# Hybrid sparse and band attention, two layers on 8 cores: slots 6 and 7 projected first, index queries between the key units, score pieces beside the last key unit

## The chip, the cores and the metric

The kernel runs on the 8 cores of one Trainium2 chip, each core with its own share of the tokens and no exchange between them. The metric is the device time in microseconds (us) of the slowest core; a kernel is run several times, and the median counts. The engines of a core are TensorE (PE, matmuls), VectorE (DVE), ScalarE (ACT), GpSimd (POOL) and SyncE (SP), which issues most DMAs. Each works off its own list of instructions in order, and waits on semaphores that the others raise.

## The reference

Two layers over 1024 prompt tokens and 64 sample tokens with 512 cached ones, width 1024, all in float32. Layer 0 normalizes the tokens, projects them to nine sets of columns, and runs two attentions: A chooses the 256 best keys of each query by an index score, B is a band of 8 chunks on the left with a bias by distance. Layer 1 has a narrower band, C, with sinks. A dense SwiGLU follows each layer. What the change touches is layer 0's projection and its index score:

```python
xp = rmsnorm(hp, norm_mix[layer])
aq, ak, av, iq, ik, iw, bq, bk, bv = split_cols(xn @ w_in, EVEN_SIZES)
iq = rope(heads(iq, IDX_HEADS, IDX_DIM), pos)
ik = rope(rmsnorm(ik, i_kn)[:, :, None, :], pos)[:, :, 0, :]
rel = jax.nn.relu(jnp.einsum('btnd,bsd->btns', iq, ik))
score = jnp.einsum('btns,btn->bts', rel, iw)
sel_score, sel = lax.top_k(score, topk)
```

## The kernel before

A core owns one tile of 128 tokens and sees up to seven tiles to the left of it: 8 slots of 128 tokens, with OWN = 7 its own tile and HALO = 6 the one before, whose outputs it computes too. The slots come in four pairs of 256 tokens (1 MB each). Every product is made of three: a float32 operand is split into a high part (ACT, `split_hi` for weights, L394, `first_hi` for tokens, L907) and a low part (POOL and DVE, `split_lo` and `split_lo_rest`, L418 and L425; DVE, `first_lo`, L1316, for tokens), and PE adds high by high, low by high and high by low (L671 to L673). Weights come in 1 MB chunks through a ring of 4 buffers (`load_chunk`, L371), raw, high and low; chunk i lies in buffer i % 4, and its high part may be written when PE has done with chunk i - 4 (`chunk_used`, L377). A group of weight columns has two chunks, one for each half of the 8 steps of k. For a chunk that is `shared` (L409), POOL makes the low parts of 5/8 of the columns in four parts and DVE those of the other 3/8; POOL makes all of others. In front of a group's first product PE waits for both (`wait_split`, L429).

Layer 0's projection (`project` of each engine) goes by units, one group of columns and one slot: `UNITS[0]` (L65) is ikv (index key, key, value; slots 0 to 7), iq (index query; 7, 6), bk and bv (slots 2 to 7), bq and aq (7, 6). For each unit PE runs 24 matmuls, ACT squares the columns (`squares`, L934), DVE sums them (`sums`, L1395), POOL makes the root (`rstd`, L1199) and the rotary tables (`tables`, L1176), DVE scales and rotates (`finish`, L1405, one unit behind), and PE transposes it two units behind (`turn`, L626), after which ACT (`turned_out`) or DVE (`blend`, L1474, for slots 2 to 5) copies it out. Chunks for later groups are split on a group's last unit (`split_in_projection`, L435).

The norm of the tokens is not applied ahead. Per pair ACT squares all columns (`first_squares`, L915), DVE folds the two halves together (`first_acc`, L1323), and PE sums over columns by a product with ones behind the even unit of the pair (`token_sums`, L618); DVE and POOL make mean, root and factors of it (`token_mean`, `token_rstd`, `token_factors`).

The index score is 32 pieces: a product of 64 rows for one tile, one index head and up to 512 keys (`piece`, L643), two behind each step of k in units 12 and 13, which ACT passes through a relu and DVE adds, weighted, to `score` (`weigh`, L1528). Two pieces that follow each other use different halves of the array's rows. The top-k is then a search by bits: a list of items for DVE (`SEARCH`, L118; the halo tile's first, 114 items, and then the rest for the own tile, 31 items) and one for ACT (`OWN_SEARCH`, L137, 26 items, the upper half of the own tile's search). How many items an engine does behind which unit stands in `ITEMS_AFTER` and `OWN_AFTER`, behind each step of attention in `ITEMS_PER_STEP` and `OWN_PER_STEP`. In the 8 B steps DVE's items are capped at the halo tile's end:

```python
topk_items(min(ITEMS_PER_STEP, HALO_ITEMS - items[0]) if n < plan.first[2] else ITEMS_PER_STEP)
```

Attention of layer 0 has 8 steps of B, 4 of A for the halo tile and 4 of A for the own tile; a step is PE's logits (L746), DVE's mask (L1631), ACT's exponentials (L1066), PE's transposes (L774), ACT's copies (L1082) and PE's product with the values (L791). For B, POOL adds bias and mask ahead (`add_bias`, L1241).

The order of the inputs on SP's queue:

```python
load_x(0)
load_chunk(sp, 0)
load_chunk(sp, 1)
load_x(1)
for dst, src in CONSTS:
    sp.dma_start(dst, src).then_inc(const_in, 16)
load_x(2)
```

Behind them come the caches of A, `load_x(3)`, chunks 2 to 5, the mask of A, and the rest. ACT starts with pair 0, chunks 0 and 1, the squares of pair 0, pair 1, the squares of pair 1 and pair 2, and then enters the units.

## Time and profile before

| | us |
|---|---|
| median of 3 runs (800.69 to 801.24) | 800.72 |
| the profiled execution | 800.21 |
| its span, slowest core (0) | 798.4 |
| spans of the 8 cores | 783.9 to 798.4 |
| PE busy | 710.7 (89%) |
| DVE busy | 509.6 (64%) |
| POOL busy | 495.4 (62%) |
| ACT busy | 413.0 (52%) |

The profile is that of core 0, the slowest. Times in it are us from the start of the span. A busy PE is not PE at its peak, since matmuls are pipelined and their ends are modelled. L12 is line 12 of the kernel before.

### The profile page before, as it was taken

What the parts mean: (1) busy time and instruction counts of PE and PEld (TensorE: products, weight loads), DVE (VectorE), ACT (ScalarE), POOL (GpSimd) and SP (SyncE); (2) the same over time, 40 slices, a digit from 0 to 9 for tenths busy, and PEclk for the clock granted to TensorE, in tenths of its full rate; (3) what the DMA queues carried; (4) which work ended last, traced back from release to release, by engine and by line L of the source; (5) the groups of instructions that cost most, each with busy time, mean ns of one, the idle gap of its engine ahead of it and who ended that gap; (6) DMA issues with size and microseconds to landing.
All of it is one profiled execution on the core that took longest, in us unless ns stands there. A gap on an engine that the chain in (4) does not pass through costs nothing.

```text
span 798.4 us, 12117 instructions; the slowest of 8 cores (783.9 to 798.4 us)
## 1 busy us (share of the span) xinstructions
PE 710.7 (89%) x4402; PEld 603.5 (76%) x4402; DVE 509.6 (64%) x1032; ACT 413.0 (52%) x688; POOL 495.4 (62%) x508
## 2 busy tenths in 40 slices
PE   1986999999889599899999999989665979999998
PEld 1985646887566367688888888877444979999998
DVE  3774487998967932866666645563654468778642
ACT  5633355774789554545344344451675344555442
POOL 3578512537854600778888788776334277889884
PEclk9999999999899899999999999997776778889999
DMA  8934800027011100655544445653112055656582
GB/s 228 292 116 144 294 1 1 27 73 251 1 53 55 53 2 22 219 188 176 206 170 167 146 147 185 216 191 112 41 66 105 7 198 210 219 211 215 189 237 80
DMA packets 21627, 110.09 MB, mean 138 GB/s; under 512 B 2880, under 2 KB 5184, under 8 KB 12480
## 3 DMA queue, kind: packets, MB, share of 16 engines
q1 hardware_dynamic: 19552, 107.68, 40.6%
q10 hardware_dynamic: 2016, 1.64, 0.6%
q8 instruction: 35, 0.57, 0.3%
q14 instruction: 24, 0.20, 0.1%
HBM read 107.02 MB, written 2.29 MB: 137 GB/s over the span
## 4 chain that ended last, share of the span: by engine, by line
PE 72%; ACT 8%; DVE 7%; issue 3%; POOL 2%; DVEq 0%; POOLq 0%; ACTq 0%
PE bank L822 14%; PE s_banks L822 13%; PE bank L823 6%; PE s_banks L823 6%; PE s_banks L671 4%; PE s_banks L672 4%; PE s_banks L673 4%; PE s_banks L746 3%; PE bank L791 3%; ACT w_hi L401 3%; PE bank L774 2%; PE bank L650 2%; PE s_banks L821 2%; ACT PT L1082 1%; PE bank L821 1%
## 5 line engine op out<-in xcount | busy, mean ns | idle before, releaser
L406 POOL TENSOR_TENSOR w_lo<-raw,w_hi 128x320 fp32r<-128x320 f32 (+5 forms) x328 | 364.3, 1139 | 163.8 <-ACT w_hi L401 163.0
L401 ACT ACTIVATE w_hi<-raw 128x2048 fp32r<-128x2048 f32 (+3 forms) x102 | 175.4, 1719 | 171.7 <-PE s_banks L821 75.6
L822 PE MATMUL s_banks<-xg_hl,w_hi 128*128 128x512 f32 (+1 forms) x420 | 138.7, 387 | 9.3 <-DVE x L1666 9.3
L406 DVE TENSOR_TENSOR w_lo<-raw,w_hi 128x768 fp32r<-128x768 f32 (+5 forms) x92 | 108.3, 1177 | 57.7 <-ACT w_hi L401 57.7
L823 PE MATMUL s_banks<-xg_hl,w_lo 128*128 128x256 f32 (+1 forms) x420 | 111.8, 266 | 0.0
L822 PE MATMUL bank<-h_hl,w_hi 128*128 128x512 f32 (+1 forms) x336 | 103.7, 373 | 0.0
L822 PEld LDWEIGHTS s_banks<-xg_hl,w_hi 128*128 128x128 f32 x420 | 84.5, 201 | 18.1 <-issue 9.8
L671 PE MATMUL s_banks<-w_hi,act_hi 128*128 128x512 f32 (+1 forms) x192 | 75.3, 392 | 22.3 <-POOL w_lo L406 22.3
L823 PE MATMUL bank<-h_hl,w_lo 128*128 128x256 f32 (+1 forms) x336 | 87.0, 259 | 0.0
L823 PEld LDWEIGHTS s_banks<-xg_hl,w_lo 128*128 128x128 f32 x420 | 85.3, 203 | 1.2
L672 PE MATMUL s_banks<-w_hi,act_lo 128*128 128x512 f32 (+1 forms) x192 | 71.7, 373 | 0.0
L673 PE MATMUL s_banks<-w_lo,act_hi 128*128 128x512 f32 (+1 forms) x192 | 71.6, 373 | 0.0
L822 PEld LDWEIGHTS bank<-h_hl,w_hi 128*128 128x128 f32 x336 | 63.3, 188 | 7.4
L671 PEld LDWEIGHTS s_banks<-w_hi,act_hi 128*128 128x128 f32 x192 | 38.0, 198 | 37.5 <-issue 27.8
L823 PEld LDWEIGHTS bank<-h_hl,w_lo 128*128 128x128 f32 x336 | 64.0, 190 | 0.4
L822 PE MATMUL bank<-xg_hl,w_hi 128*128 128x512 f32 (+1 forms) x196 | 63.7, 383 | 0.0
L823 PE MATMUL bank<-xg_hl,w_lo 128*128 128x256 f32 (+1 forms) x196 | 51.6, 264 | 0.0
L1210 POOL TENSOR_SCALAR head_rstd<-head_ss,tok_eps 128x8 f32<-128x8 f32 (+2 forms) x24 | 8.1, 336 | 65.2 <-DVE head_ss L1402 64.5
L1365 DVE TENSOR_SCALAR_CACHE_REDUCE flags<-score,ranking 128x896 bf16<-128x896 int16 (+2 forms) x40 | 46.9, 1171 | 1.3
L1082 ACT ACTIVATE PT<-bank 128x512 f32<-128x512 f32 (+1 forms) x72 | 34.0, 541 | 18.5 <-PE bank L774 18.2
L822 PEld LDWEIGHTS bank<-xg_hl,w_hi 128*128 128x128 f32 x196 | 38.7, 197 | 3.9
L673 PEld LDWEIGHTS s_banks<-w_lo,act_hi 128*128 128x128 f32 x192 | 37.4, 195 | 5.4
(207 smaller groups left out, 1483.3 us busy)
## 6 DMA issues: line engine op xcount, KB each, us to landing
raw<-in_w SPq DMA_DIRECT2D x66, 1024.0 KB, 6.0
raw<-in_w SPq DMA_DIRECT2D x32, 704.0 KB, 4.8
x_stage<-in_x_slots SPq DMA_DIRECT2D x8, 512.0 KB, 8.5
raw<-in_w SPq DMA_DIRECT2D x2, 656.0 KB, 10.8
consts<-in_consts SPq DMA_DIRECT2D x1, 1033.5 KB, 13.9
bias<-in_bias SPq DMA_DIRECT2D x1, 1028.0 KB, 6.8
score<-in_a_mask SPq DMA_DIRECT2D x1, 1024.0 KB, 6.0
kT_b<-in_cache_b_kT SPq DMA_DIRECT2D x1, 1024.0 KB, 10.6
```

The costliest lines, as they stand in the source:

```text
L401: act.activation(w_hi[i % RING][:, 0:w], raw[i % RING][:, 0:w], ACT.Copy).then_inc(hi_made, 1)
L406: return eng.tensor_tensor(w_lo[i % RING][:, c0:c1], raw[i % RING][:, c0:c1], w_hi[i % RING][:, c0:c1].bitcast(F32), ALU.subtract)
L671: pe.matmul(out, x_hi(k), hi, start=(k == 0), stop=False)
L672: pe.matmul(out, x_lo(k), hi, start=False, stop=False)
L673: mm = pe.matmul(out, x_hi(k), lo, start=False, stop=(k == KT - 1))
L746: mm = pe.matmul(dst[:, c:c + w], query(job, pair, r), keys(job, pair, r, c // P, w), start=True, stop=True)
L791: mm = pe.matmul(bank(6)[64 * half:64 * half + 64, P * place_:P * place_ + q], values(job, pair, half, b), PT[:, c:c + q], start=(b == 0), ...
L821: return pe.matmul(out[:, 0:2 * n], hi, x_hl[:, :, 0:n], start=False, stop=True)
L822: pe.matmul(out[:, 0:2 * n], hi, x_hl[:, :, 0:n], start=first, stop=False)
L823: return pe.matmul(out[:, 0:n], lo, x_hl[:, 0, 0:n], start=False, stop=False)
L1082: act.activation(dst, src, ACT.Copy).then_inc(s.pt_out, 1)
L1365: ins = dve.tensor_scalar(flags, src, b_, None, ALU.is_ge, ALU.add, accum_out=at_least[:, ts])
```

## The change

The units of layer 0 begin with ikv 6 and 7, then iq 7 and 6, then ikv 0 to 5; the rest keeps its order. Pair 3 (slots 6 and 7) is loaded first (`PAIR_ORDER`). Chunks 2 and 3 (iq) are loaded ahead of the third pair and split by ACT before the units, and their low parts are shared by POOL and DVE in units 0 and 1. The score pieces move from units 12 and 13 to units 10 and 12, the first sixteen with keys 0 to 511 of both tiles and the second with the other keys, and the numbers of search items behind the units are set anew. The squares are folded into their own first half, without a tile of their own, and the squares of the second to fourth pair move to units 0, 5 and 7 of ACT. Index queries move to the place that the folded squares had.

```diff
@@ -62,7 +62,9 @@
 
-UNITS = [[(g, s) for g, x in enumerate(EVEN_GROUPS) for s in unit_slots(0, x[0])],
+PAIR_ORDER = [3, 0, 1, 2]
+KEYS_FIRST = [(0, HALO), (0, OWN), (1, OWN), (1, HALO)] + [(0, s) for s in range(HALO)]
+UNITS = [KEYS_FIRST + [(g, s) for g, x in enumerate(EVEN_GROUPS) if g > 1 for s in unit_slots(0, x[0])],
          [(0, OWN), (0, HALO), (1, OWN), (2, OWN), (1, HALO), (2, HALO)]]
@@ -70,6 +72,11 @@
     return min(u for u, x in enumerate(UNITS[layer]) if x[0] == g)
+
+
+def pair_number(s):
+
+    return PAIR_ORDER.index(s // 2)
 
@@ -98,15 +105,15 @@
 
-PIECES = [(t, h + (g ^ swap), 512 * g, min(512, P * (TILE_SLOT[t] + 1) - 512 * g)) for t in range(2) for swap in range(2)
-          for h in range(0, 8, 2) for g in range(2)]
-FIRST_PIECE_UNIT = 12
+PIECES = [(t, h + ((t + swap) % 2), 0, 512) for h in range(0, 8, 2) for swap in range(2) for t in range(2)]
+PIECES += [(t, h, 512, P * (TILE_SLOT[t] + 1) - 512) for t in range(2) for h in range(8)]
+PIECE_UNITS = (last_unit(0, 0) + 1, last_unit(0, 0) + 3)
 
...
 def pieces_in(u, k=None):
-    n = 16 * (u - FIRST_PIECE_UNIT)
-    if not 0 <= n < len(PIECES):
+    if u not in PIECE_UNITS:
         return range(0)
+    n = 16 * PIECE_UNITS.index(u)
     return range(n, n + 16) if k is None else range(n + 2 * k, n + 2 * k + 2)
@@ -131,12 +138,12 @@
 SEARCH += [("take_over", 0, None)] + bits_of(0, False, range(OWN_LATE - 1, -1, -1)) + finals_of(0)
-ITEMS_AFTER = {12: 4, 13: 4, 14: 6, 15: 3, **{u: 10 for u in range(16, 22)}, 22: 3, 23: 3, 24: 3}
+ITEMS_AFTER = {12: 8, 13: 5, 14: 5, 15: 5, **{u: 10 for u in range(16, 22)}, 22: 3, 23: 3, 24: 3}
 ITEMS_PER_STEP = 5
...
 OWN_SEARCH += [("count", False, b) for b in range(15, OWN_LATE - 1, -1)]
-OWN_AFTER = {13: 1, 14: 1, 15: 1, **{u: 2 for u in range(16, 22)}, 22: 3}
+OWN_AFTER = {13: 2, 14: 1, 15: 1, **{u: 3 - u % 2 for u in range(16, 22)}, 22: 2}
 OWN_PER_STEP = 1
@@ -249,11 +256,10 @@
         x_sq = z("x_sq", [P, KT, 2 * P], 84)
-        x_acc = z("x_acc", [P, KT // 2, 2 * P], 102)
 
...
         p_out = z("p_out", [P, 3, 512], 106)
-        kT_b, iqT, ikT = z("kT_b", [P, 4, B_SLOTS, P], 64), z("iqT", [P, 2, 4, P], 76), z("ikT", [P, SLOTS * P], 80)
+        kT_b, iqT, ikT = z("kT_b", [P, 4, B_SLOTS, P], 64), z("iqT", [P, 2, 4, P], 102), z("ikT", [P, SLOTS * P], 80)
         score = z("score", [P, 2, SLOTS * P], 84)
@@ -380,7 +386,8 @@
                 if half == 0:
-                    eng.wait_ge(half_used, l * len(GROUPS[0]) + g + 1)
+                    before = sum(1 for n in range(len(GROUPS[l])) if last_unit(l, n) < last_unit(l, g))
+                    eng.wait_ge(half_used, l * len(GROUPS[0]) + before + 1)
                 else:
@@ -408,7 +415,7 @@
 
-            return i < 2 or 4 <= i < 8 or i >= UP[0]
+            return i < 8 or i >= UP[0]
 
@@ -435,8 +442,11 @@
             g = UNITS[layer][u][0]
+            last = u == last_unit(layer, g) and (layer or g != 1)
+            if layer == 0 and u == last_unit(0, 0) + 2:
+                g, last = 1, True
             i = PROJ[layer] + 2 * g + RING + (0 if before else 1)
-            if u == last_unit(layer, g) and i < OUT[layer]:
+            if last and i < OUT[layer]:
                 split(eng, i)
@@ -561,7 +571,8 @@
                     k = slice(4 * i, 4 * i + 4)
-                    sp.dma_start(x_stage[c % 2][:, k, :], a["x_slots"][c][:, k, :]).then_inc(stage_in[c % 2][i], 16)
+                    src = a["x_slots"][PAIR_ORDER[c]][:, k, :]
+                    sp.dma_start(x_stage[c % 2][:, k, :], src).then_inc(stage_in[c % 2][i], 16)
 
@@ -570,23 +581,23 @@
                 sp.dma_start(dst, src).then_inc(const_in, 16)
+            load_chunk(sp, 2)
+            load_chunk(sp, 3)
             load_x(2)
...
             load_x(3)
-            load_chunk(sp, 2)
-            load_chunk(sp, 3)
             load_chunk(sp, 4)
             load_chunk(sp, 5)
-            sp.wait_ge(tok_acc, 4)
+            sp.wait_ge(tok_sum, 4)
             sp.dma_start(score[:], a["a_mask"]).then_inc(mask_in, 16)
...
             sp.dma_start(kT_b[:, :, 0:4, :], a["cache_b_kT"]).then_inc(bk_cache_in, 16)
-            sp.wait_ge(unit_mm, 2)
+            sp.wait_ge(unit_mm, UNITS[0].index((0, 1)) + 1)
             sp.dma_start(v_b[:, 0:4, :], a["cache_b_v"]).then_inc(bv_cache_in, 16)
@@ -642,8 +653,8 @@
                 t, h, c, w = PIECES[i]
-                if i == 0:
-                    pe.wait_ge(tr_out, count_units(turned, 0, last_unit(0, 1)))
+                if i % 16 == 0:
+                    pe.wait_ge(tr_out, count_units(turned, 0, PIECE_UNITS[i // 16] - 3))
                 if i >= 3:
@@ -661,7 +672,7 @@
                         if layer == 0 and g == 0 and s % 2 == 0:
-                            pe.wait_ge(x_lo_made, KT * (s // 2) + k + 1)
+                            pe.wait_ge(x_lo_made, KT * pair_number(s) + k + 1)
                         if layer and u == 0:
@@ -679,11 +690,11 @@
                     if layer == 0 and g == 0 and s % 2 == 0:
-                        c = s // 2
+                        c = pair_number(s)
                         pe.wait_ge(tok_acc, c + 1)
...
                             pe.wait_ge(tok_mean, 1)
-                        token_sums([[x_acc[:, k, P * i:P * i + P] for k in range(KT // 2)] for i in range(2)],
+                        token_sums([[x_sq[:, k, P * i:P * i + P] for k in range(KT // 2)] for i in range(2)],
                                    token_bank(c))
@@ -909,12 +920,12 @@
                         act.wait_ge(stage_in[c % 2][k // 4], 16 * (c // 2 + 1))
-                    act.activation(act_hi[c][:, k, :], x_stage[c % 2][:, k, :], ACT.Copy,
+                    act.activation(act_hi[PAIR_ORDER[c]][:, k, :], x_stage[c % 2][:, k, :], ACT.Copy,
                                    scale=norm_gain[:, 0, k:k + 1]).then_inc(x_hi_made, 1)
...
                 if c:
-                    act.wait_ge(tok_acc, c)
+                    act.wait_ge(tok_sum, c)
                 act.activation(x_sq[:], x_stage[c % 2][:], ACT.Square).then_inc(x_sq_made, 1)
@@ -939,7 +950,7 @@
                     c = tok_col(layer, s)
-                    act.wait_ge(tok_made, 3 * (4 * layer + (0 if layer else s // 2) + 1))
+                    act.wait_ge(tok_made, 3 * (4 * layer + (0 if layer else pair_number(s)) + 1))
                     dst = v_c[:, s - 5, :] if layer else v_a[:, s, :]
@@ -1017,19 +1028,17 @@
                             if i == 0:
-                                act.wait_ge(unit_mm, 2)
+                                act.wait_ge(unit_mm, UNITS[0].index((0, 1)) + 1)
                             if i >= 4:
...
                     store(layer, u - 2)
-                    if layer == 0 and u == 2:
-                        first_hi(3)
                     if layer == 0 and u in (1, 3):
-                        first_squares(2 + u // 2)
-                    if layer == 0 and u in (3, 4):
-                        split_hi(act, u - 1)
+                        first_hi(2 + u // 2)
+                    if layer == 0 and u in (0, 5, 7):
+                        first_squares(1 + u // 3)
                     if u >= 2:
@@ -1153,8 +1162,8 @@
             first_hi(1)
-            first_squares(1)
-            first_hi(2)
+            split_hi(act, 2)
+            split_hi(act, 3)
             for layer, n in ((0, N0), (1, N1)):
@@ -1204,7 +1213,7 @@
                         pool.wait_ge(unit_read, UBASE[l] + v + 1)
-                    pool.wait_ge(tok_made, 3 * (4 * layer + (0 if layer else s // 2) + 1))
+                    pool.wait_ge(tok_made, 3 * (4 * layer + (0 if layer else pair_number(s)) + 1))
                     pool.wait_ge(unit_ss, n)
@@ -1218,19 +1227,15 @@
                 for u in range(len(UNITS[layer])):
-                    if layer == 0 and u % 2 == 0 and u < SLOTS:
-                        token_rstd(u // 2, u)
+                    if layer == 0 and UNITS[0][u][0] == 0 and UNITS[0][u][1] % 2 == 0:
+                        token_rstd(pair_number(UNITS[0][u][1]), UNITS[0][u][1])
                     if u:
...
                     rstd(layer, u)
-                    if layer == 0 and 4 <= u < 8:
-                        i, half = divmod(u, 2)
-                        w = CHUNKS[i] // 2
-                        ins = lo_part(pool, i, w * half, w * half + w)
-                        if half:
-                            ins.then_inc(lo_made, 1)
+                    if layer == 0 and u < 2:
+                        split_lo(pool, 2 + u)
                     if u + 1 < len(UNITS[layer]):
@@ -1246,7 +1251,7 @@
                         m, head, far = 2 * n + h, 2 * i + h, 640 - NB + 1
-                        if m == 1:
+                        if m == 0:
                             pool.wait_ge(piece_mm, len(PIECES))
@@ -1316,16 +1321,15 @@
                     dve.wait_ge(x_hi_made, KT * c + k + 1)
-                    dve.scalar_tensor_tensor(act_lo[c][:, k, :], x_stage[c % 2][:, k, :], norm_gain[:, 0, k:k + 1],
-                                             act_hi[c][:, k, :].bitcast(F32), ALU.mult,
+                    hi, lo = [x_[PAIR_ORDER[c]][:, k, :] for x_ in (act_hi, act_lo)]
+                    dve.scalar_tensor_tensor(lo, x_stage[c % 2][:, k, :], norm_gain[:, 0, k:k + 1], hi.bitcast(F32), ALU.mult,
                                              ALU.subtract).then_inc(x_lo_made, 1)
...
                 dve.wait_ge(x_sq_made, c + 1)
-                if c:
-                    dve.wait_ge(tok_sum, c)
-                dve.tensor_tensor(x_acc[:], x_sq[:, 0:KT // 2, :], x_sq[:, KT // 2:KT, :], ALU.add).then_inc(tok_acc, 1)
+                half = x_sq[:, 0:KT // 2, :]
+                dve.tensor_tensor(half, half, x_sq[:, KT // 2:KT, :], ALU.add).then_inc(tok_acc, 1)
 
@@ -1532,7 +1536,7 @@
                 if i >= 2:
-                    dve.wait_ge(piece_add, i - 1)
+                    dve.wait_ge(piece_add, i if PIECES[i - 1][0::2] == (t, c) else i - 1)
                 dve.scalar_tensor_tensor(sc, relu_o[:, i % 4, 0:w], idx_w[:, t, h:h + 1], sc, ALU.mult,
@@ -1550,29 +1554,32 @@
                 for u in range(n_units):
-                    opens_pair = layer == 0 and u % 2 == 0 and u < SLOTS
+                    opens_pair = layer == 0 and UNITS[0][u][0] == 0 and UNITS[0][u][1] % 2 == 0
                     if opens_pair:
-                        token_mean(u // 2, token_bank(u // 2), u)
-                        if u == 0:
-                            first_acc(1)
+                        s = UNITS[0][u][1]
+                        pair = pair_number(s)
+                        token_mean(pair, token_bank(pair), s)
                     early = u and (opens_pair or u == n_units - 1 or layer == 0 and len(pieces_in(u)))
...
                     if opens_pair:
-                        token_factors(u // 2, u)
-                    if layer == 0:
+                        token_factors(pair, s)
+                    if layer == 0 and u in PIECE_UNITS:
+                        split_lo_rest(dve, RING + u - last_unit(0, 0))
                         for i in pieces_in(u):
...
                         finish(layer, u - 1)
-                    if layer == 0 and u in (1, 3):
-                        first_lo(2 + u // 2)
+                    if layer == 0 and u < 2:
+                        split_lo_rest(dve, 2 + u)
                     if layer == 0 and u in (2, 4):
-                        first_acc(1 + u // 2)
+                        first_lo(1 + u // 2)
+                    if layer == 0 and u in (1, 5, 7):
+                        first_acc(1 + u // 3)
                     if layer and u in (1, 2):
                         split_lo_rest(dve, PROJ[1] + 3 + u)
-                    if layer == 0 and last_unit(0, 0) <= u < last_unit(0, 0) + 4:
+                    if layer == 0 and u in (last_unit(0, 0), last_unit(0, 0) + 2):
                         split_lo_rest(dve, RING + u - last_unit(0, 0))
```

## Rows read from the trace of the kernel before

**Rows 1.** Windows of two stretches: busy us and instructions of each engine, clock, DMA.

```profile
126.00:195.00 69.00, 69.00 (x319) 56.86 (x316) 62.30 (x137) 46.39 (x84) 34.84 (x35) 1.00 0.31 100
...
262.00:278.00 16.00, 6.29 (x53) 4.23 (x53) 15.44 (x25) 6.77 (x13) 10.37 (x9) 0.83 0.18 66
```

**Rows 2.** Timeline of PE, head: start us, us, instruction, idle before with its releaser.

```profile
29.00 0.31 PE L673 MATMUL s_banks<-w_lo,act_hi 128*128 128x328 f32 x1
...
51.02 0.44 PE L637 MATMUL s_banks<-consts,p_out 128*64 128x128 f32 x4 [2.03 <-DVE kT_a L1486]
...
55.16 1.84 PE L622 MATMUL bank<-ones,x_acc 128*128 128x1 f32 x16
...
62.70 0.44 PE L637 MATMUL s_banks<-consts,p_out 128*64 128x128 f32 x4 [1.48 <-DVE kT_a L1486]
...
71.34 0.80 PE L671 MATMUL s_banks<-w_hi,act_hi 128*128 128x512 f32 x1 [5.17 <-POOL w_lo L406]
...
74.48 0.40 PE L672 MATMUL s_banks<-w_hi,act_lo 128*128 128x512 f32 x1
...
82.30 0.48 PE L671 MATMUL s_banks<-w_hi,act_hi 128*128 128x512 f32 x1
```

**Rows 3.** Windows: the DMA rate (last column, GB/s) from 15 to 25 us.

```profile
15.00:25.00 10.00, 7.85 (x37) 7.58 (x37) 7.56 (x13) 7.30 (x11) 7.13 (x9) 1.00 0.90 268
```

**Rows 4.** Timeline of POOL and ACT up to the factor of unit 0.

```profile
21.31 0.81 POOL L1193 TENSOR_TENSOR cos_g<-consts 128x192 f32<-128x192 f32 x1 [0.73 <-DMA ranking<-in_column_gain]
...
28.87 0.35 ACT L944 ACTIVATE v_a<-s_banks,tok_rstd 128x128 f32<-128x128 f32 x1
...
30.43 0.85 POOL L1213 TENSOR_TENSOR head_rstd<-head_rstd,neg_half 128x3 f32<-128x3 f32 x1
```

**Rows 5.** Groups by shape, head (ACT to 130 us): count, busy us, mean ns.

```profile
L406 POOL TENSOR_TENSOR w_lo<-raw,w_hi 128x320 fp32r<-128x320 f32 x16 | 14.1, 919 | 1.9 <-ACT w_hi L401 1.9
...
L406 POOL TENSOR_TENSOR w_lo<-raw,w_hi 128x205 fp32r<-128x205 f32 x8 | 7.0, 902 | 12.8 <-ACT w_hi L401 12.8
...
L1319 DVE SCALAR_TENSOR_TENSOR act_lo<-x_stage,norm_gain,act_hi 128x256 fp32r<-128x256 f32 x32 | 16.2, 576 | 6.9 <-ACT act_hi L912 6.9
...
L1328 DVE TENSOR_TENSOR x_acc<-x_sq 128x1024 f32<-128x1024 f32 x4 | 5.0, 1245 | 0.8 <-ACT x_sq L918 0.8
...
L406 DVE TENSOR_TENSOR w_lo<-raw,w_hi 128x768 fp32r<-128x768 f32 x4 | 4.4, 1092 | 2.5 <-ACT w_hi L401 2.5
...
L1449 DVE TENSOR_TENSOR s_banks<-s_banks,head_rstd 128x192 f32<-128x192 f32 x8 | 2.9, 356 | 2.8 <-POOL head_rstd L1213 2.8
...
L1536 DVE SCALAR_TENSOR_TENSOR score<-relu_o,idx_w,score 128x512 f32<-128x512 f32 x3 | 2.1, 749 | 0.1
...
L401 ACT ACTIVATE w_hi<-raw 128x2048 fp32r<-128x2048 f32 x6 | 11.5, 1922 | 2.4 <-PE s_banks L673 2.4
```

**Rows 6.** Timeline of DVE: first and last of five instructions that finish an iq unit.

```profile
75.83 0.76 DVE L1451 TENSOR_SCALAR s_banks<-s_banks,tok_rstd 128x512 f32<-128x512 f32 x1 [3.73 <-PE s_banks L673]
...
78.02 0.69 DVE L1472 TENSOR_TENSOR p_out<-p_out,bank 128x512 f32<-128x512 f32 x1
```

**Rows 7.** Timeline of PE: score pieces of two following steps of k.

```profile
95.15 1.13 PE L650 MATMUL bank<-ikT,iqT 64*128 64x512 f32 x4
...
97.10 1.13 PE L650 MATMUL bank<-ikT,iqT 64*128 64x512 f32 x4
```

**Rows 8.** Timelines of PE, ACT, DVE in the B steps of the first attention.

```profile
226.84 1.36 PE L746 MATMUL s_banks<-kT_b,qT_b 64*128 64x512 f32 x8
...
244.31 2.78 PE L746 MATMUL s_banks<-kT_a,qT_a 64*128 64x512 f32 x8 [1.33 <-DVE neg_max L1631]
...
229.61 1.16 ACT L991 ACTIVATE own_flags<-score,ranking 128x1024 uint8<-128x1024 f32 x1
...
231.42 1.34 ACT L1082 ACTIVATE PT<-bank 128x512 f32<-128x512 f32 x3
...
235.70 0.82 DVE L1631 CUSTOM_DVE_ANT_0 L<-s_banks,added 128x640 f32<-128x640 f32 x1 [0.88 <-POOL added L1260]
```

## The prediction, made before the changed kernel was run

> **What bounds the kernel now.** I read the windows first, to see which stretches TensorE (PE) fills, then PE's timeline in the head of the program, then the other engines there, and last the steps of the first attention. PE is the pole: in 126 to 195 us it is busy for 69.00 of 69.00 us, and it is busy for under half of 262 to 278, where VectorE (DVE) alone works off the top-k search of the core's own tile [rows 1]. So in the projection only PE's holes are worth anything. There are three before the first bk unit at 82.30: 2.0 us ending at 51.02, 1.5 ending at 62.70 (both wait for DVE's blends), and 5.2 ending at 71.34, where the second half of the index query (iq) weights waits for GpSimd's (POOL) split [rows 2]. After the last the clock is at 1.2 GHz: from 71.34 to 74.48 stand 7 matmuls, 0.45 each, where one at 2.4 GHz takes 0.23; 7 x 0.22 = 1.5 us lost [rows 2]. What the change can get back here is 2.0 + 1.5 + 5.2 + 1.5 = 10.2 us. In the first attention ScalarE (ACT) puts a count of the own search into each B step: one began at 229.61, and the copy behind it at 231.42, 1.8 us later [rows 8].
>
> **The change part by part.** The order of units becomes ikv 6, 7, iq 7, 6, ikv 0 to 5, bk, and so on. PE's work stays the same; I lay its holes out anew.
>
> *Start of iq.* ikv 7 ends at 29.15, as now (its last matmul starts at 29.00, the next unit's first 0.15 later) [rows 2], for pair 3 takes the place of pair 0 in the load order. Then PE needs chunk 2 split. Its two chunks queue on SP behind the constants, which have landed at 21.3 (POOL's first table waits for them) [rows 4]. At the 268 GB/s of 15 to 25 us [rows 3] 1.05 MB takes 3.9, so they land near 25.2 and 29.1. ACT splits both before its first squares: 29.1 + 1.9 [rows 5] = 31.0. From ACT's first step for unit 0 to the end of POOL's power it now takes 28.87 to 31.28, 2.4 us [rows 4], so POOL is free at 33.4. It then does 5/8 of chunk 2 in four parts of 0.92 [rows 5]: 3.7, ready at 37.1. DVE's 3/8 takes 1.1 [rows 5] and lies beside it. PE waits **8.0** where it ran ikv 2 before. Bounds: squares where they are now give 31.28 + 3.7 = 35.0, a wait of 5.9; a landing 1.5 later gives 9.5. I take 8.0, as the load rate is the row nearest.
>
> After that wait, longer than the one that ended at 71.34, I take the same loss of clock, **1.5** (none to 1.5 more). Chunk 3: POOL goes on with two tables (0.8 each, as at 21.31), the factor of unit 1 (1.2) and four parts (3.7) [rows 4, 5]: 43.6. PE's first half, 7 matmuls of 0.45 and 5 of 0.23 as from 71.34 on, takes 4.3 and ends at 41.4: **2.2** of waiting (0.5 to 3).
>
> *Squares folded in place.* The addition costs what it cost, 1.2 [rows 5]; but squares of pair c now wait until PE has summed pair c-1, and stand at units 0, 5 and 7. The tight one is the third pair. When PE has summed unit 4's tokens, DVE, which waits in order for that, has 0.1 of mean, iq's finish of 2.9 (75.83 to 78.71) [rows 6], some 1.6 of factors, ACT's squares and sums, 8 low parts of 4.05 together, a second sum 0.35, a finish of five instructions near 0.3 = 1.5, and the fold 1.2 [rows 5]: 11.7. PE meanwhile has two units with their turns, 2 x 4.14 (51.02 to 55.16) [rows 2] = 8.3. Then it waits **3.3** for that fold (0 if ACT's part overlaps more, 4.5 if DVE is slowed). The fourth pair has no low parts in front and passes.
>
> *ikv to bk.* Before, the two iq units stood between; now bk follows the last ikv unit, and bk's chunk 4 lies in the ring buffer of chunk 0, which that unit still reads. ACT may split it from half of the last unit on; POOL splits after the factor of that unit: squares and sums 0.9, factor 1.2, parts 3.7 [rows 4, 5], 5.8 behind the unit, less PE's turn of 0.45: **5.4** (5.0 to 6). Score pieces do not fill this, as each follows the matmuls that wait. Chunk 5's split lies under the pieces: nothing, or 0.6 without them. The clock again **1.5**.
>
> *Pieces.* The same 32 products, two per step of k, and PE needs 1.95 for such a step (95.15 to 97.10), 1.13 of it for the pair [rows 7]. The eight products of 384 columns used to be paired with one of 512; now they pair with each other, so four pairs take 384/512 of 1.13: 4 x 0.28 = **-1.1** (0 to -1.1). In the second sixteen every addition on DVE now waits for the one ahead of it; two of 0.75 [rows 5] are 1.5, under PE's 1.95: nothing, or 0.1 of queueing per add, 1.6, if the waits cost that.
>
> *Search.* DVE does 92 items before attention, not 86. But in the B steps the halo search is capped at its own end, reached a step earlier now, and then DVE idles as now; the own tile's tail in 262 to 278 [rows 1] keeps its items: nothing (a scan moved a step forward may cost 1.9). ACT does 21 counts before attention, not 18, so steps 5 to 7 have none: 3 x 1.8 = 5.4 at most. The three PE steps from 226.84 to 244.31 hold them [rows 8], but DVE's mask of step 7 at 235.70 waits for POOL's addition [rows 8], which this does not hasten. Ends 0 and 5.4; I take the middle, **-2.7**, as POOL's row stands between the items.
>
> *Queues.* SP: chunks 2 and 3 now stand ahead of the third pair (landing near 33, needed at 62) and the caches; the mask waits for PE's fourth token sum (near 81; before, for DVE's fourth fold), with chunks 6 to 8 and the B caches behind it; the first piece is near 93, bk's cache later still. 1 MB takes 3.9: nothing, and if that cover went, 4 us.
>
> At the start, beside a busy DVE, eight POOL parts of 205 columns took 0.90 each, as long as 320 columns later (0.92) [rows 5], so POOL's price may hang on what DVE does. The Trainium skill (SBUF — State Buffer, Who interferes with whom) says that a DVE instruction with two SBUF inputs locks GpSimd's reads out for its whole length. By it DVE's share would stand whole in POOL's chain, 3 x 1.1 = 3.3 more, 811.9 in all; the sum keeps the row of 320.
>
> Sum: 8.0 + 1.5 + 2.2 + 3.3 + 5.4 + 1.5 - 10.2 - 1.1 - 2.7 = **+7.9**. The profiled execution took 800.21 (span 798.4, 1.8 around it): 808.1. It lies 0.5 under the median of the runs, 800.72, so I forecast **808.6**.
>
> **The rivals.** *Faster: the B steps gain all.* Place: the three steps of [rows 8]; price 5.4. It decides once the head costs under 3.8. The head's low ends (5.9, 1.5, 0.5, 0, 5.0, 1.5, less 10.2 and 1.1) give +3.1, so 800.7 + 3.1 - 5.4 = 798.4. For it: ACT is in PE's way at 231.42; against: POOL at 235.70. *Same: the head at its low ends, the middle of the B steps*: 800.7 + 3.1 - 2.7 = 801.1. It needs the loads to land at 26 or so and DVE's fold in time. *Slower still: POOL beside DVE.* If the twelve exposed parts go at the rate of the 205-column row, 0.90 x 320/205 = 1.41 for 0.92, they cost 12 x 0.49 = 5.9: 814.5. The row of 205 columns speaks for it; that DVE and POOL mostly take turns in the new head speaks against. The Trainium skill's rule (SBUF — State Buffer, Who interferes with whom) is of this kind, and the rows bear it out so far as 205 columns took the time of 320. That the change does not do what it says: the pieces do come earlier, but by the cap the search ends no earlier; that is in the forecast.
>
> **How the numbers follow.** Forecast 0.63, all-gained 0.13, head at its low ends 0.12, POOL slowed 0.12. The range 800.0 to 813.5 leaves out the first rival and the far half of the last. A measurement here can tell about 0.2%, 1.6 us, from no change: under 799.1 is faster (0.13), up to 802.3 the same (0.12), above it slower (0.63 + 0.12 = 0.75).
>
> **What would show it.** Right: PE's timeline has a hole of 6 to 9 us ending near 37 at the first iq unit, released by POOL's w_lo; one of about 3 before the token sums of the third pair, released by DVE's fold; one over 5 before the first bk unit, again w_lo; matmuls at 0.43 behind the first and the last; the first bk unit near 92 for 82.30; no ACT counts in the last three B steps, which take 2 to 3 less. Wrong: iq running on at 29, bk right behind the last ikv unit, or the three B steps shorter by over 5.

## The result and the profile after

The changed kernel took 1.0218 times the time of the kernel before, 95% interval 1.0166 to 1.0269: by 800.70, the median of before in those runs, 818.2 (814.0 to 822.2). The ratios here and below leave out only the executions that a low granted clock slowed most, and some cores of the others still ran at 0.90 to 0.92, so that beside a ratio, or in place of one where too few executions are left, the median span of all cores at a mean granted clock of 0.925 or more is to be read (the changed kernel in these runs: 806.6). The profiled execution, 811.23 with a span of 809.4 on core 1, is the shortest. Up to the start of the output projection it is 327.45 for 307.77 on core 0 of before, 19.7 later; behind it, it took 482.0, where core 0 of before, at a granted clock of 0.81 from 652 to 710 us, took 490.7 (core 2 of before 481.7), so that 8.7 of the loss are not to be seen in its span. I forecast 808.6, and 813.5 as the upper end.

TensorE (PE) first, the rows that answer to [rows 2] and [rows 7]. Timeline of PE on core 1 of the changed kernel: start us, us, instruction, idle time before it with its releaser.

```profile
37.30 0.79 PE L682 MATMUL s_banks<-w_hi,act_hi 128*128 128x512 f32 x1 [8.56 <-POOL w_lo L413]
44.18 0.50 PE L682 MATMUL s_banks<-w_hi,act_hi 128*128 128x512 f32 x1 [1.39 <-POOL w_lo L413]
...
70.45 3.57 PE L633 MATMUL bank<-ones,x_sq 128*128 128x1 f32 x16 [2.31 <-DVE x_sq L1332]
73.96 0.69 PE L648 MATMUL s_banks<-consts,p_out 128*64 128x128 f32 x4
...
79.47 0.44 PE L648 MATMUL s_banks<-consts,p_out 128*64 128x128 f32 x4
...
96.09 0.77 PE L682 MATMUL s_banks<-w_hi,act_hi 128*128 128x512 f32 x1 [5.79 <-POOL w_lo L413]
97.64 2.08 PE L661 MATMUL bank<-ikT,iqT 64*128 64x512 f32 x4
101.05 1.13 PE L661 MATMUL bank<-ikT,iqT 64*128 64x512 f32 x4
...
123.53 1.13 PE L661 MATMUL bank<-ikT,iqT 64*128 64x512 f32 x4 [2.19 <-DVE kT_a L1490]
126.11 2.08 PE L661 MATMUL bank<-ikT,iqT 64*128 64x512 f32 x4
129.03 1.13 PE L661 MATMUL bank<-ikT,iqT 64*128 64x512 f32 x4
...
209.56 0.73 PE L651 MATMUL s_banks<-consts,p_out 128*128 128x128 f32 x4 [2.16 <-DVE p_out L1449]
...
218.55 1.36 PE L757 MATMUL s_banks<-kT_b,qT_b 64*128 64x512 f32 x8 [0.83 <-ACT qT_b L985]
```

The three waits that I laid out are there, at 37.30, 70.45 and 96.09. The two at 123.53 and 209.56, behind the first bk unit, I had not. And after most of them PE goes on at half speed: the token sums at 70.45 take 3.57 (1.84 in [rows 2]), the products at 97.64 and 126.11 take 2.08 (1.13 in [rows 7]). The windows say the same; PEclk is the last but two of the columns, the granted clock as a share of 2.4 GHz.

```profile
37.30:47.20 9.90, 8.51 (x26) 6.05 (x28) 6.90 (x14) 0.00 (x0) 8.21 (x12) 0.72 0.80 286
70.45:79.50 9.05, 9.04 (x47) 8.50 (x47) 2.19 (x10) 0.45 (x2) 3.91 (x7) 0.64 0.00 0
96.00:114.00 18.00, 17.91 (x60) 7.36 (x60) 10.68 (x15) 7.68 (x15) 3.98 (x4) 0.87 0.77 274
120.00:139.00 19.00, 16.81 (x62) 6.99 (x62) 16.48 (x21) 9.37 (x16) 11.46 (x10) 0.91 0.30 111
139.00:207.40 68.40, 68.40 (x314) 56.24 (x312) 62.59 (x136) 48.34 (x91) 29.89 (x26) 1.00 0.22 71
207.40:218.50 11.10, 8.16 (x33) 6.53 (x32) 9.01 (x18) 4.83 (x7) 8.59 (x12) 0.85 0.47 191
```

From 139.00 to 207.40 PE is full at full clock, as in [rows 1]. All of the loss ahead of the attention lies in the other windows. What made the first wait, ACT and POOL on core 1, against [rows 4]:

```profile
24.99 1.92 ACT L408 ACTIVATE w_hi<-raw 128x2048 fp32r<-128x2048 f32 x1 [5.43 <-DMA raw<-in_w]
28.31 1.91 ACT L408 ACTIVATE w_hi<-raw 128x2048 fp32r<-128x2048 f32 x1 [1.40 <-DMA raw<-in_w]
...
32.40 0.85 POOL L1222 TENSOR_TENSOR head_rstd<-head_rstd,neg_half 128x3 f32<-128x3 f32 x1
33.22 4.03 POOL L413 TENSOR_TENSOR w_lo<-raw,w_hi 128x320 fp32r<-128x320 f32 x4
...
40.61 3.51 POOL L413 TENSOR_TENSOR w_lo<-raw,w_hi 128x320 fp32r<-128x320 f32 x4
```

Chunk 2 landed at 25.0 and its high part was ready at 26.9, but POOL began on the low part only at 33.22, behind unit 0's factor. What made the two new waits, DVE and POOL around unit 12, then ACT and DVE around unit 22:

```profile
121.28 0.68 DVE L1449 TENSOR_TENSOR p_out<-s_banks,head_rstd 128x512 f32<-128x512 f32 x1
122.00 0.95 DVE L413 TENSOR_TENSOR w_lo<-raw,w_hi 128x768 fp32r<-128x768 f32 x1
...
123.14 0.34 DVE L1490 SCALAR_TENSOR_TENSOR kT_a<-s_banks,consts,kT_a 128x128 f32<-128x128 f32 x1
...
123.52 9.59 POOL L413 TENSOR_TENSOR w_lo<-raw,w_hi 128x320 fp32r<-128x320 f32 x8
...
125.94 2.61 DVE L1540 SCALAR_TENSOR_TENSOR score<-relu_o,idx_w,score 128x512 f32<-128x512 f32 x2
...
192.97 1.46 ACT L1018 ACTIVATE score<-score,ranking 128x1024 bf16<-128x1024 int16 x1
201.59 1.15 ACT L1002 ACTIVATE own_flags<-score,ranking 128x1024 uint8<-128x1024 f32 x1 [7.16 <-DVE score L1382]
203.40 0.58 ACT L961 ACTIVATE p_sq<-s_banks 128x512 f32<-128x512 f32 x1
...
207.61 0.58 ACT L961 ACTIVATE p_sq<-s_banks 128x512 f32<-128x512 f32 x1
...
208.83 0.68 DVE L1449 TENSOR_TENSOR p_out<-s_banks,head_rstd 128x512 f32<-128x512 f32 x1
```

The product at 123.53 waits for the turn of unit 9, whose keys DVE blends at 123.14, behind a finish and a part of a split. At unit 21 ACT comes to a count that needs the merged scores and stands 7.16 us for DVE's merge (L1382, which ends at 201.56); the squares of unit 22 are queued behind it and come at 203.40, those of unit 23 behind two counts more at 207.61, and PE's turn of unit 22 waits for the finish that DVE does after them.

In the attention steps, the row for 244.31 of [rows 8] is now

```profile
264.15 2.78 PE L757 MATMUL s_banks<-kT_a,qT_a 64*128 64x512 f32 x8 [1.33 <-DVE neg_max L1638]
```

45.60 after the first B logits, where it was 48.31. What holds the steps now, DVE on core 1:

```profile
255.77 0.82 DVE L1638 CUSTOM_DVE_ANT_0 L<-s_banks,added 128x640 f32<-128x640 f32 x1 [3.38 <-POOL added L1265]
257.68 0.82 DVE L1638 CUSTOM_DVE_ANT_0 L<-s_banks,added 128x640 f32<-128x640 f32 x1 [1.08 <-POOL added L1265]
```

DVE's mask of the last B step waits for POOL's addition, as the prediction's bound had it, and the second half of PE's first A logits waits for that mask.

### The profile page after: what moved, and what is told of

Same layout as the page of the kernel before. It is cut to its first block, busy times and chain, and to the rows that moved or that the text cites. A ratio compares the mean times of both kernels' runs of the same rounds, so it can differ in the third digit from the quotient of the medians.

```text
span 809.4 us, 12130 instructions; the slowest of 8 cores (803.9 to 809.4 us)
## 1 busy us (share of the span) xinstructions
PE 707.8 (87%) x4402; PEld 596.7 (74%) x4402; DVE 524.1 (65%) x1034; ACT 415.5 (51%) x688; POOL 498.8 (62%) x512
## 4 chain that ended last, share of the span: by engine, by line
PE 65%; DVE 13%; ACT 8%; issue 4%; POOL 2%; DVEq 0%; ACTq 0%; POOLq 0%
PE bank L833 13%; PE s_banks L833 13%; PE bank L834 6%; PE s_banks L834 6%; PE s_banks L757 3%; DVE flags L1369 3%; PE bank L802 3%; ACT w_hi L408 3%; PE s_banks L682 2%; PE bank L785 2%; PE bank L661 2%; PE s_banks L683 2%; PE s_banks L684 2%; PE s_banks L832 2%; ACT PT L1091 1%
## 5 line engine op out<-in xcount | busy, mean ns | idle before, releaser
L413 POOL TENSOR_TENSOR w_lo<-raw,w_hi 128x320 fp32r<-128x320 f32 (+5 forms) x332 | 349.1, 1080 | 152.1 <-ACT w_hi L408 151.6
L413 DVE TENSOR_TENSOR w_lo<-raw,w_hi 128x768 fp32r<-128x768 f32 (+5 forms) x94 | 117.4, 1249 | 52.1 <-ACT w_hi L408 52.0
L833 PE MATMUL s_banks<-xg_hl,w_hi 128*128 128x512 f32 (+1 forms) x420 | 136.1, 380 | 10.8 <-DVE x L1673 10.8
L833 PEld LDWEIGHTS s_banks<-xg_hl,w_hi 128*128 128x128 f32 x420 | 81.7, 194 | 19.8 <-issue 11.3
L834 PEld LDWEIGHTS s_banks<-xg_hl,w_lo 128*128 128x128 f32 x420 | 82.3, 196 | 1.3
L833 PE MATMUL bank<-xg_hl,w_hi 128*128 128x512 f32 (+1 forms) x196 | 61.6, 372 | 0.0
L1305 POOL TENSOR_TENSOR h_hl<-f_h,h_hl 128x256 fp32r<-128x256 f32 (+1 forms) x44 | 45.8, 1043 | 0.0
```

The costliest lines, as they stand in the source:

```text
L413: return eng.tensor_tensor(w_lo[i % RING][:, c0:c1], raw[i % RING][:, c0:c1], w_hi[i % RING][:, c0:c1].bitcast(F32), ALU.subtract)
L833: pe.matmul(out[:, 0:2 * n], hi, x_hl[:, :, 0:n], start=first, stop=False)
L834: return pe.matmul(out[:, 0:n], lo, x_hl[:, 0, 0:n], start=False, stop=False)
L1305: pool.tensor_tensor(h_hl[:, u, 1, 0:n], f_h[:, u % 2, 0:n], h_hl[:, u, 0, 0:n].bitcast(F32), ALU.subtract).then_inc(h_lo_made, 1)
```

## The experiments

Two theories. Mine: the loss is five orders of queues (POOL at chunk 2 and at chunk 4, DVE at the third pair's fold, DVE and POOL at the second sixteen products, ACT at the merged counts), each to be undone by itself. The rival: one late resource or the clock sets the end, and a wait that is removed comes back elsewhere. The table has the median over the 8 cores, from the profile of each run: start of the first bk unit, from there to the first B logits, from there to the output projection; then the ratio to the kernel before with its interval; last the median span described above (the kernel before: 788.3 to 788.6 beside each of these).

| kernel | bk starts | to B logits | to output projection | ratio | span |
|---|---|---|---|---|---|
| before | 81.67 | 113.7 | 111.0 | | 788.3 |
| changed | 94.81 | 122.5 | 109.1 | 1.0218 (1.0166 to 1.0269) | 806.6 |
| changed, again (e11, cores 0 to 3) | 96.4 | 121.3 | 109.2 | | 806.7 |
| e1 counts behind unit 23 | 94.72 | 119.3 | 112.9 | 1.0248 (1.0223 to 1.0274) | 809.2 |
| e2 blend first | 96.19 | 121.2 | 109.5 | 1.0212 (1.0189 to 1.0234) | 806.5 |
| e3 chunks 2, 3 first | 86.45 | 122.6 | 109.3 | 1.0105 (1.0075 to 1.0135) | 797.3 |
| e4 third pair earlier | 91.93 | 122.5 | 109.2 | 1.0190 (1.0149 to 1.0231) | 803.3 |
| e5 chunks 6, 7 later | 95.60 | 118.7 | 110.1 | 1.0185 (1.0137 to 1.0234) | 804.0 |
| e6 18 counts | 97.00 | 118.6 | 109.6 | 1.0296 (1.0145 to 1.0448) | 804.7 |
| e7 e3 + e4 + chunk 4 | 80.41 | 121.8 | 108.7 | 1.0076 (1.0025 to 1.0126) | 793.6 |
| e8 before + counts | 82.06 | 116.3 | 109.9 | 0.9980 (0.9935 to 1.0025) | 787.8 |
| e9 all mends | 81.98 | 116.2 | 110.6 | | 788.4 |
| e10 query on each side | 82.78 | 113.8 | 112.3 | | 789.6 |
| e12 high part earlier | 79.16 | 113.8 | 112.3 | 0.9960 (0.9942 to 0.9977) | 785.9 |

**e1, the merged counts behind unit 23.**

```diff
-OWN_AFTER = {13: 2, 14: 1, 15: 1, **{u: 3 - u % 2 for u in range(16, 22)}, 22: 2}
+OWN_AFTER = {13: 2, 14: 1, 15: 1, **{u: 3 - u % 2 for u in range(16, 21)}, 21: 1, 23: 3}
```

> The three counts of the own search that need the merged scores move from units 21 and 22 to behind unit 23; their number stays 21. Theory (ScalarE stands 7.16 us at unit 21 for VectorE's merge, and the squares of unit 22 queue behind it): TensorE's wait of 2.16 us at 209.56 falls under 0.5 and the slow turn after it goes, attention starts 3 to 4 us earlier (near 215 for 218.55). Rival (VectorE's six further search items alone make it late): the wait stays over 1.5 and attention starts within 1 us of 218.55.

The wait at the turn of unit 22 went, with DVE's items as they were, so ACT's queue made it. But the time did not fall: PE waits 1.84 us for the finish of a last unit at 216.43, in the first B step, and the first A logits come 42.0 behind the B logits on core 0, where it was 39.0. ACT on core 0 shows what stands ahead of it: the three counts and the bias come before unit 24's squares, which come at 209.85.

```profile
206.24 1.15 ACT L1002 ACTIVATE own_flags<-score,ranking 128x1024 uint8<-128x1024 f32 x1
208.04 1.91 ACT L1049 ACTIVATE bias<-bias 128x2056 f32<-128x2056 f32 x1
209.85 0.58 ACT L961 ACTIVATE p_sq<-bank 128x512 f32<-128x512 f32 x1
```

The B logits come 3.2 earlier counted from bk, and all of it is lost behind them (112.9 for 109.1). Behind unit 23 the counts delay squares as they did at units 21 and 22; my expectation missed that.

**e6, the merged counts left to the attention, as before; e8, the changed counts alone in the kernel before.**

```diff
-OWN_AFTER = {13: 2, 14: 1, 15: 1, **{u: 3 - u % 2 for u in range(16, 22)}, 22: 2}
+OWN_AFTER = {13: 2, 14: 1, 15: 1, **{u: 3 - u % 2 for u in range(16, 21)}, 21: 1}
```

> The three counts of the own search that need merged scores are left to the attention steps, as in the kernel before; all else as changed. Theory (those three on ScalarE ahead of the squares of units 22 and 23 cost the wait at 209.56): no wait over 0.5 in units 21 to 25, attention starts 2 to 3.5 us earlier counted from the first bk matmul (120.0 on core 0), and the gain of 2.7 in the three steps before the first A logits is lost, so the first A logits come within 1 us of the changed kernel's, counted the same way. Rival (VectorE's six more search items are late by themselves): a wait of 1 to 2 us stays.

> The kernel before, with the changed kernel's counts of search items on VectorE (13 for 8 up to unit 13, 92 for 86 before attention) and ScalarE (21 for 18) alone. Theory (the counts put ScalarE's first merged count at unit 21 ahead of unit 22's squares): a wait of about 2 us at the turn of unit 22 here too, attention starts 2 to 4 us later than 196.0, and the three steps before the first A logits take 2.7 less: total within 0.2% of before. Rival (the wait needs the later head): no such wait, attention at 196.0 within 0.5, total 2.7 less than before (ratio 0.9966).

In e6 no wait is left in units 21 to 25 and the B logits come 3.9 earlier, for 0.5 lost behind them, not 2.7. A part of the 3.9 is the half clock behind the wait: where the changed kernel kept its clock there (cores 0, 4 and 5, 120.0 to 120.1), e6 is 2.0 earlier on the cores like them (0 and 2, 118.0). In e8 the wait is there with the old head, at the same place; ACT and PE on core 0:

```profile
181.75 1.15 ACT L991 ACTIVATE own_flags<-score,ranking 128x1024 uint8<-128x1024 f32 x1 [7.33 <-DVE score L1378]
...
189.70 0.66 PE L640 MATMUL s_banks<-consts,p_out 128*128 128x128 f32 x4 [1.70 <-DVE p_out L1445]
```

The counts cost 2.6 ahead of the B logits and give 0.4 to 1.2 back behind them (109.9 for 110.3 on cores 1 to 3, 109.9 for 111.0 in the median); the ratio cannot tell that from nothing. The way to the first A logits does get shorter by 2.4 (39.3 for 41.7 in the median), near the 2.7 that I expected, but the A steps behind it take 1.8 more (70.6 for 68.8). In the new order the three counts are a clear loss, 3.9 for 0.5.

**e2 and e5, the second sixteen products.** In e2 DVE's blend of unit 9 goes first at unit 11; e5 has this and splits chunks 6 and 7 from unit 13 on.

```diff
+                    blend_first = layer == 0 and u == PIECE_UNITS[1] - 1
+                    if blend_first:
+                        blend(layer, u - 2)
                     sums(layer, u)
...
-            if layer == 0 and u == last_unit(0, 0) + 2:
+            if layer == 0 and u == last_unit(0, 0) + 4:
                 g, last = 1, True
```

> At unit 11 VectorE's blend of unit 9 goes ahead of its sums, finish and split part. Theory (the second sixteen score products wait at unit 12 for unit 9's keys, which VectorE blends too late): TensorE's wait of 2.19 us at 123.53 goes, the half-speed stretch after it too (one step of k there took 2.9 for 1.95), attention starts 3 to 4 us earlier. Rival (ScalarE's and VectorE's work for the pieces is the limit there): the wait is replaced by waits of the following products on piece additions, and unit 12 ends within 1 us of 139.0 as before.

> Unit 9's blend goes first at unit 11, and chunks 6 and 7 are split from unit 13 on (VectorE's rests at 13 and 14) instead of at unit 11, so that no split stands ahead of or beside the second sixteen score products. Theory (with the blend in time, VectorE's additions hold the products back: they begin behind a finish and a split part and take 1.04 us each beside GpSimd's split, 0.74 without): additions return to 0.75, TensorE's steps of k to 1.95 and 1.74, unit 12 ends 41.5 - 3.5 = 38 us or less after the first bk matmul; attention starts 3 to 4 us earlier counted from there. Rival (ScalarE's rectified copies or the chained additions themselves are the limit): additions stay at 1.0 or the steps of k over 2.0.

e2 took the wait away and gained next to nothing (1.3 to the B logits): its rival was right. DVE on core 0 of e2, and PE there:

```profile
125.18 1.51 DVE L413 TENSOR_TENSOR w_lo<-raw,w_hi 128x768 fp32r<-128x768 f32 x1
126.62 11.40 DVE L1540 SCALAR_TENSOR_TENSOR score<-relu_o,idx_w,score 128x512 f32<-128x512 f32 x11
...
130.67 1.50 PE L661 MATMUL bank<-ikT,iqT 64*128 64x384 f32 x4
132.99 1.62 PE L661 MATMUL bank<-ikT,iqT 64*128 64x384 f32 x4
```

The additions begin at 126.62, behind a split part, and are slow beside POOL's split of chunks 6 and 7; steps of k go from 1.74 to 2.3. In e5, on core 1, with that split out of the way, they begin 3.8 after the blend (5.2 in e2), and the B logits come 3.8 earlier than in the changed kernel:

```profile
123.09 10.88 DVE L1540 SCALAR_TENSOR_TENSOR score<-relu_o,idx_w,score 128x512 f32<-128x512 f32 x14
```

Both rows join additions of 512 and of 384 columns (eight and three in e2, eight and six in e5), so a mean over them, like the 1.04 of my expectation, is no price. Groups by shape give it (count, busy us, mean ns, idle before): the additions of 512 columns in e2 (core 0, 126.6 to 134.4 us) and e5 (core 1, 123.0 to 129.8), then POOL's parts in e2 beside them (127.45 to 133.7) and in the changed kernel alone (core 1, 33.3 to 35.6):

```profile
L1540 DVE SCALAR_TENSOR_TENSOR score<-relu_o,idx_w,score 128x512 f32<-128x512 f32 x6 | 7.2, 1199 | 0.5
L1540 DVE SCALAR_TENSOR_TENSOR score<-relu_o,idx_w,score 128x512 f32<-128x512 f32 x8 | 6.0, 750 | 0.8
...
L413 POOL TENSOR_TENSOR w_lo<-raw,w_hi 128x320 fp32r<-128x320 f32 x5 | 6.4, 1307 | 0.0
L413 POOL TENSOR_TENSOR w_lo<-raw,w_hi 128x320 fp32r<-128x320 f32 x3 | 2.5, 858 | 0.0
```

Two additions of 1.20 with 0.1 in front of each are 2.6, over PE's 1.95 for a step; two of 0.75 are 1.7, under it. In e5 the wait at the turn of unit 22 is still there (1.7), but the granted clock stays at 1.00 behind it on the cores at full clock (all but 4 and 5), so that a part of the 3.8 is what that wait cost in the changed kernel.

The Trainium skill (SBUF — State Buffer, Who interferes with whom) says that a VectorE instruction with two SBUF inputs contends with a GpSimd instruction that reads SBUF. The trace agrees: beside each other the additions go from 0.75 to 1.20 and POOL's parts from 0.86 to 1.31. But neither stands for the whole length of the other, as the prediction's second sum (811.9) had it: one of each alone is 1.61, and side by side POOL does a part each 1.31 and DVE an addition each 1.22 (8.57 for seven).

**e3, e4 and e7, the head.** In e3 POOL splits chunks 2 and 3 ahead of unit 0's factor; in e4 ACT squares the third pair ahead of unit 4's squares and DVE folds it at unit 4; e7 has both, and chunk 4's low part ahead of unit 9's factor.

```diff
-                    rstd(layer, u)
-                    if layer == 0 and u < 2:
-                        split_lo(pool, 2 + u)
+                    if layer == 0 and u == 0:
+                        split_lo(pool, 2)
+                        split_lo(pool, 3)
+                    rstd(layer, u)
...
+                    if layer == 0 and u == 4:
+                        first_squares(2)
                     squares(layer, u)
```

> GpSimd splits chunks 2 and 3 ahead of unit 0's factor, and VectorE its rest of chunk 2 ahead of unit 0's sums. Theory (the 8.56 us wait at 37.30 is the order of GpSimd's queue: the chunk has landed at 25 and its high part is ready at 26.9): the wait shrinks to 2 to 3.5 us, iq starts near 31 to 32.5 and the first bk unit 5 to 8 us earlier than 96.09. Rival (the landing and ScalarE's split set it, or the work that is put behind comes late instead): iq starts over 35, or the gain is given back in later waits and bk starts over 94.

> The third pair's squares on ScalarE and their fold on VectorE move from unit 5 to unit 4, ahead of unit 4's squares and of the low parts of the fourth pair. Theory (in-place folding makes the third pair's sums wait for VectorE's queue): the wait of 2.31 us at 70.45 falls under 0.5, its slow sums (3.6 for 1.8) and the half-speed unit after it return to full speed, bk starts 3 to 6 us earlier than 96.09. Rival (the half clock there comes from the two waits before it, 8.56 and 1.39, not from this one): the wait goes but bk starts only 2 us earlier.

> The early split of chunks 2 and 3, the third pair's squares and fold at unit 4, and chunk 4's low part on GpSimd ahead of unit 9's factor, together. Theory (the three waits are three queue orders and independent): first wait 2 to 3.5, none over 1 before the third pair's sums, the wait before the first bk unit 4.3 to 4.8 for 5.8; the first bk unit starts 11 to 14 us earlier than in the changed kernel (near 83), the total 12 to 15 less. Rival (they share one late resource, GpSimd, so that the waits move on): bk starts over 87.

All three came out by the theory, e3 and e7 a little above their ranges: in e3 iq starts at 29.83 on core 0, bk 8.4 earlier; in e7 bk is 14.4 earlier. In e4 bk is 3.1 earlier counted from the start of iq, for a wait of 2.31 of which 0.6, for a finish of DVE, is left. The wait of e7 ahead of bk, on core 1, is 1.3 shorter than the changed kernel's 5.79. The first row is e3's, the second, in a fence of its own, e7's:

```profile
29.83 0.50 PE L682 MATMUL s_banks<-w_hi,act_hi 128*128 128x512 f32 x1 [2.26 <-POOL w_lo L413]
```

```profile
81.82 0.76 PE L682 MATMUL s_banks<-w_hi,act_hi 128*128 128x512 f32 x1 [4.47 <-POOL w_lo L413]
```

With e7, bk starts where it started before, 80.41 for 81.67, and the span falls by 806.7 - 793.6 = 13.1.

**e9, all mends; e11, the changed kernel again.** The edits are those of e3, e4, e5, e6 and e7 together.

> The changed kernel with all five mends: chunks 2 and 3 split first, third pair's squares and fold at unit 4, chunk 4's low part ahead of unit 9's factor, unit 9's blend first and chunks 6 and 7 split from unit 13 on, 18 counts of the own search for 21. Theory (five queue orders, each worth what it gave alone): first bk unit near 81, from the first score product to attention 113 to 114 (120.9 changed, 112.2 the same stretch of before), from there to the output projection 109.6; the output projection starts near 305 as in the kernel before (305.4), total within 0.4% of before (ratio 0.997 to 1.004). Rival (VectorE's backlog is what is left): the stretch from the first score product on stays over 116, ratio 1.006 or more.

> The changed kernel itself, beside the two others on the same chip. Theory (the loss is in the order of queues up to the output projection, the same on any chip): ratio 1.016 to 1.027 as measured, output projection 20 to 23 us later than before. Rival (the loss hangs on the chip's granted clock): ratio under 1.012.

The median span is 788.4 for 788.3 of the kernel before, and 806.7 for the changed kernel on the same chip, where the output projection starts 21.1 later than in the rows of before (326.7 on cores 0 to 3, for 305.6): by the median span the five orders are the whole loss. The output projection of e9's profile starts at 308.1 in the median and not near 305, as on cores 1, 2 and 6 it takes 113.9 to 115.5 from the B logits, on the others 109.1 to 110.6. From the first score product to the B logits it is 114.7, just over the 113 to 114 of the theory. From the first bk unit it is 116.2, 2.5 more than before: the wait ahead of bk is still there, and the window behind it, on core 0, has a clock of 0.84, 18 x 0.16 = 2.9 us.

```profile
82.00:100.00 18.00, 18.00 (x56) 7.24 (x56) 12.98 (x21) 7.60 (x14) 5.01 (x6) 0.84 0.79 250
```

**e10 and e12, another order of the units.** One index query unit between the key units and one behind them, so that a unit stands between the last key unit and bk; products and search as before, the folds at units 1, 3 and 5. e12 also moves the fourth pair's high parts on ACT from unit 3 to unit 2.

```diff
-KEYS_FIRST = [(0, HALO), (0, OWN), (1, OWN), (1, HALO)] + [(0, s) for s in range(HALO)]
+KEYS_FIRST = [(0, HALO), (0, OWN), (1, OWN)] + [(0, s) for s in range(HALO)] + [(1, HALO)]
```

> One index query unit between the key units and one behind them (order of units: keys 6, 7, query 7, keys 0 to 5, query 6, bk), chunks 2 and 3 split first, the folds at units 1, 3 and 5, score products at units 12 and 13 and search counts of before. Theory (the wait before bk, 5.8 us and the slow clock behind it, is there because no unit stands between the last key unit and bk): no wait over 1 ahead of the first bk unit, which starts near 75 to 77; attention starts 5 to 8 us earlier than in the kernel before, and the total is 4 to 7 less (ratio 0.991 to 0.995). Rival (a wait of the key units for low parts or sums takes its place): bk at 80 or later, ratio 0.998 or more.

> The order with one index query on each side of the key units, and the fourth pair's high parts on ScalarE at unit 2 (where it waits 3.92 us for TensorE) instead of at unit 3, ahead of which unit 1's keys then go. Theory (the 5.23 us wait at 52.49 is those eight high parts and the three stores ahead of unit 1's keys in ScalarE's queue, and nothing else is late): no wait over 1 between 35 and the first bk unit, which starts near 76 to 77.5 (83.0 without the move, 81.5 in the kernel before); attention starts near 190, 4 to 6 earlier than in the kernel before; on cores of the same clock the span is 4 to 6 less than before's 788, near 783. Rival (a load or a low part of the fourth pair is as late as ScalarE): a wait of 2 or more before unit 7, bk at 79 or later, span within 2 of before's.

No wait over 1 is left at the first bk unit in either. But e10 has a new one, as its rival said, though for keys on ACT and not for low parts or sums; PE and ACT on core 0:

```profile
52.49 1.09 PE L649 MATMUL s_banks<-consts,p_out 128*128 128x128 f32 x4 [5.23 <-ACT kT_a L983]
...
48.73 3.30 ACT L921 ACTIVATE act_hi<-x_stage,norm_gain 128x256 fp32r<-128x256 f32 x8 [0.82 <-issue]
```

In e12 that wait is 1.50 on this core, up to 2.5 on others, behind three stores and unit 3's squares. So bk, at 79.16, is on the rival's side (79 or later), and the span, 2.6 under that of the kernel before on like cores, lies between the rival's 2 and the 4 to 6 that I expected. The ratio is 0.9960 (0.9942 to 0.9977): this order beats both kernels.

## Why the prediction was wrong

The sign was right and the size was not: +7.9 forecast, about +18 measured. By the terms of the sum, on core 1 of the profiled execution, three of them from the runs named:

| term | forecast | measured |
|---|---|---|
| waits for chunks 2 and 3 | 8.0 + 2.2 | 8.56 + 1.39 |
| third pair's fold | 3.3 | 2.31 |
| chunk 4 | 5.4 | 5.79 |
| half clock behind chunk 2, the fold, chunk 4 | 1.5, 0, 1.5 | 3.0, 3.1, 2.1 |
| second sixteen products | 0 | 3.8 (e5) |
| merged counts ahead of the squares | 0 | 3.9 (e6) |
| products of 384 columns | -1.1 | -0.8 (e5) |
| attention steps | -2.7 | -2.7, on like cores -1.7 |

Less the 10.2 of the old head, the measured column adds up to 20.2 with the last term at -2.7, 0.5 over the 19.7 found at the output projection; the two terms of e5 and e6 overlap in the half clock behind the turn of unit 22, and e9 has 6.3 for both and not 7.7.

**The waits of the head** were right in place, releaser and, on core 1, size, each within 1 us (over the eight cores the first is 6.9 to 10.7; the fold's sum, 11.7 less 8.3, is 3.4 and not the 3.3 that I wrote). The landing of chunk 2 at 25.0 (25.2 forecast) and POOL's start behind unit 0's factor (33.2 for 33.4) came out step by step; e3, e4 and e7 show that each is the order of a queue.

**The half clock was mis-sized.** I took 1.5 behind two waits from the 7 matmuls of [rows 2] and none behind the fold. The iq unit from 37.30 to the turn at 47.12 took 9.82, less 1.39 of waiting and 5.44 at full clock: 3.0. The sums at 70.45 took 1.7 more and the unit up to 79.47 1.4 more: 3.1. Behind 96.09 the first two steps took 2.1 more. That is 5.2 over the forecast, less 1.0 by which the fold's wait was shorter.

**The second sixteen products failed outright.** I counted the additions (two of 0.75 under 1.95) and found them covered, but moving the products from units 12 and 13 to 10 and 12 also moved them past two things: unit 9's blend, which must come first and stood behind a finish and a split part, and POOL's split of chunks 6 and 7, which slows the additions of 512 columns from 0.75 to 1.20. I had walked the queues of the first batch and not those of the second. The prediction's rival of POOL slowed beside DVE had the right mechanism in the wrong place: POOL's exposed parts took 1.01 and 0.88 in the head, not 1.41.

**The search failed in its sign.** I read the three more counts on ACT as three fewer in the attention steps, worth 2.7, and costed them at nothing ahead of it. All three need the merged scores, the first of them at unit 21, so ACT waits there for DVE with the squares of units 22 and 23 behind it. e6 puts this at 3.9 (2.0 where the clock did not fall) for 0.5 gained, e8 at 2.6 for 0.4 to 1.2 together with DVE's six items.

**The attention steps** seemed exact, 45.60 for 48.31, but that is luck. The cores differ: the kernel before takes 48.31 on core 0 and 47.3 on core 1, so that against core 1 the gain is 1.7, and 1.4 at the output projection. And not all of it is the counts: in e6, with them back in the steps, it is 46.5 in the median (45.8 in the changed kernel), in e12, with the counts of before, 46.0 to 50.5. POOL's addition, the bound that I named, is what the last step now waits for.

What stays open is why PE falls to half clock behind some waits and not behind others as long (below); no run here separates that.

## What to carry to other kernels

When a step is moved, walk every queue from its new place back to what it needs, and list what now stands ahead of that on the same engine: the two steps that were costed at nothing here were both a producer queued behind unrelated work. A count or a flag that needs another engine's result is placed by when that result is there, not by how much time its own engine has left. A wait that is removed is worth its length only if the next engine is on time, so mends are tried together as well as one by one.
